# A hybrid decoder step on eight cores: eleven buffers instead of seven for cached keys and values

### What is the reference?

```python
def cross_attn(hn, k, v, w_q, w_xo):
    n, t, _ = hn.shape
    q = (hn @ w_q).reshape(n, t, X_HEADS, X_HEAD_DIM)
    s = jnp.einsum("bthd,bmhd->bhtm", q, k).astype(jnp.float32) * (X_HEAD_DIM ** -0.5)
    p = jax.nn.softmax(s, axis=-1).astype(v.dtype)
    o = jnp.einsum("bhtm,bmhd->bthd", p, v).reshape(n, t, D_MODEL)
    return o @ w_xo

    # in layer(), around it:
    merged = jax.nn.sigmoid(ga) * (y_a @ w_branch_a) + jax.nn.sigmoid(gb) * (y_b @ w_branch_b)
    h = x + merged @ w_mix_out
    h = h + cross_attn(rmsnorm(h, norm_x_g), k_mem, v_mem, w_q, w_x_out)
    h = h + jnp.square(jax.nn.relu(rmsnorm(h, norm_mlp_g) @ w_up)) @ w_down
```

### Which lines change?

There are eleven buffers for cached keys and values. The four new ones lie in an array KX of 8 KB for each partition, which is taken from the scratch for DMA descriptors: that is set to 8192 bytes (16384 when not set). They come first in the rotation, and their first loads wait for unit GB 15 in place of the first mix unit. The loads of blocks 4 to 10 wait for the first mix unit, and block i from 11 on for block i - 11. The wait for the stores of the convolution's state moves from block 0 to block 4, the first that uses an old buffer.

```diff
-NKV = 7
+NKV = 11
@@
-    nc = bass.Bass("TRN2", target_bir_lowering=False)
+    nc = bass.Bass("TRN2", target_bir_lowering=False, dynamic_dma_scratch_size=8192)
@@
+        KX = sb("KX", [P, 2048])
         kvr = [t[:, c:c + 512].bitcast(BF16) for t, c in (
-            (rbc, 0), (rbc, 512), (CA, 0), (CA, 512), (CA, 1024), (S, 1156), (S, 1668))]
+            (KX, 0), (KX, 512), (KX, 1024), (KX, 1536), (rbc, 0), (rbc, 512), (CA, 0), (CA, 512), (CA, 1024), (S, 1156),
+            (S, 1668))]
@@
             for i, u in enumerate(kv_units):
-                need = PE[kv_units[i - NKV]] if i >= NKV else PE["mix", 0]
+                need = PE[kv_units[i - NKV]] if i >= NKV else PE["GB", 15] if i < 4 else PE["mix", 0]
                 loads.append((need, PE[u], u[0], i))
@@
-                    if i == 0:
+                    if i == 4:
                         e.wait_ge(conv_out, 32)
```

### What did one profiled run look like?

One profiled execution on the slowest core, in us unless ns is written; L12 is line 12 of the kernel. 1 busy time (PEld: TensorE's weight loads), 2 busy tenths in 40 slices (PEclk: granted clock), 3 DMA queues, 4 the chain that ended last, 5 costly groups with the idle time before them and its releaser, 6 DMA issues.

```text
span 2335.4 us, 34625 instructions; the slowest of 8 cores (2321.1 to 2335.4 us)
## 1 busy us (share of the span) xinstructions
PE 2231.9 (96%) x15246; PEld 1369.3 (59%) x15246; DVE 641.5 (27%) x637; ACT 329.7 (14%) x488; POOL 149.0 (6%) x284
## 2 busy tenths in 40 slices
PE   4999999999999999989998999999999999999994
PEld 2656666666666656556665566666666666666662
DVE  1273333222223311224546211111111111111114
ACT  2520010100000022210115110001000110011110
POOL 0000000000000000122221000000000000000000
PEclk8999999999999999999999999999999999999997
DMA  8545545545455594789996343334333433343334
GB/s 207 134 82 102 97 85 99 92 75 92 75 94 94 119 222 73 121 131 147 163 155 103 73 73 72 58 70 73 70 59 71 73 68 61 71 73 66 61 55 162
DMA packets 51266, 226.01 MB, mean 97 GB/s; under 512 B 6192, under 2 KB 8624, under 8 KB 32304
## 3 DMA queue, kind: packets, MB, share of 16 engines
q0 software_dynamic: 40320, 189.06, 47.2%
q1 hardware_dynamic: 10800, 34.75, 4.5%
HBM read 400.63 MB, written 12.20 MB: 177 GB/s over the span
## 4 chain that ended last, share of the span: by engine, by line
PE 89%; DMA 6%; DVE 2%; issue 1%; ACT 1%; POOL 0%; DVEq 0%; SPq 0%; ACTq 0%; POOLq 0%
PE accA L563 40%; PE accB L563 40%; DMA Z<-xT 2%; DMA wbuf<-w_mix 1%; PE mb L678 1%; PE mb L666 1%; DMA CA<-cv 1%; PE accA L595 1%; DMA rbc<-ck 1%; PE accB L595 1%; DVE BIG L1361 1%; PE accB L827 1%; DMA rbc<-cv 1%; PE accA L827 1%; PE mb L739 0%
## 5 line engine op out<-in xcount | busy, mean ns | idle before, releaser
L563 PE MATMUL accB<-M,wbuf 128*128 128x384 bf16 x2208 | 369.2, 326 | 4.0 <-ACT M L1017 2.1
L563 PE MATMUL accA<-M,wbuf 128*128 128x384 bf16 x2208 | 369.2, 326 | 3.3 <-DMA wbuf<-w_mix 3.3
L563 PE MATMUL accB<-BIG,wbuf 128*128 128x384 bf16 (+1 forms) x1920 | 325.0, 328 | 0.0
L563 PE MATMUL accA<-BIG,wbuf 128*128 128x384 bf16 (+1 forms) x1920 | 322.6, 326 | 1.2 <-ACT sts L973 1.2
L563 PE MATMUL accB<-Z,wbuf 128*128 128x384 bf16 x1824 | 307.4, 329 | 0.0
L563 PE MATMUL accA<-Z,wbuf 128*128 128x384 bf16 x1824 | 304.9, 327 | 0.0
L563 PEld LDWEIGHTS accB<-M,wbuf 128*128 128x128 bf16 x2208 | 213.5, 98 | 143.9 <-issue 5.8
L563 PEld LDWEIGHTS accA<-M,wbuf 128*128 128x128 bf16 x2208 | 213.2, 98 | 141.4 <-issue 3.3
L563 PEld LDWEIGHTS accB<-BIG,wbuf 128*128 128x128 bf16 x1920 | 188.1, 98 | 127.7 <-issue 2.6
L563 PEld LDWEIGHTS accA<-BIG,wbuf 128*128 128x128 bf16 x1920 | 187.5, 98 | 126.7 <-issue 1.4
L563 PEld LDWEIGHTS accB<-Z,wbuf 128*128 128x128 bf16 x1824 | 178.8, 98 | 119.3 <-issue 4.5
(11 more groups left out here) (216 smaller groups left out, 1222.1 us busy)
## 6 DMA issues: line engine op xcount, KB each, us to landing
wbuf<-w_up POOLq DMA_DIRECT2D x32, 1024.0 KB, 8.2
wbuf<-w_down POOLq DMA_DIRECT2D x32, 1024.0 KB, 8.1
Z<-xT SPq DMA_DIRECT2D x16, 577.0 KB, 9.9
BIG<-xT SPq DMA_DIRECT2D x16, 576.0 KB, 34.4
y<-BIG SPq DMA_DIRECT2D x16, 576.0 KB, 5.3
wbuf<-w_cx POOLq DMA_DIRECT2D x8, 1024.0 KB, 9.9
wbuf<-w_v POOLq DMA_DIRECT2D x8, 1024.0 KB, 12.0
wbuf<-w_bu POOLq DMA_DIRECT2D x8, 1024.0 KB, 10.5
```

Source lines behind the costliest of these rows:

```text
L563: m = e.matmul(a[:, t, 0:w], lhsT=wb[:, k0 + k, col:col + P], rhs=src[:, k0 + k, t * NW:t * NW + w], start=(k == 0), stop=(k == nk - 1))
```

### How long did it take before?

| what | value |
|---|---|
| time, median of 3 | 2336.64 us (2336.48 to 2337.05) |
| profiled execution: span of its slowest core | 2335.4 us (the 8 cores: 2321.1 to 2335.4) |
| TensorE busy | 2231.9 us, 96% |
| VectorE, ScalarE, GpSimd busy | 27%, 14%, 6% |
| moved by the software queue (GpSimd's loads) | 189.06 MB, 47.2% of 16 engines |
| moved by the hardware queue (SyncE's) | 34.75 MB, 4.5% |
| mix stage | from 810 to 942 us |
| heads | from 942 to about 1290 us |

### What was predicted before the run?

TensorE, busy 96% of the span, was taken to bound the kernel. From 2336.6 us, 9 us less waiting in the heads and 7.5 us more in the mix stage gave 2335.1 us; predicted 2335 us, range 2328 to 2343.

### Did it help?

About level: a run takes 0.2% less time than it did.

The kernel with the change takes 2333.87 us, against 2338.76 us for the kernel before in the same comparison (medians). The ratio is 0.998, with a 95% interval of 0.9973 to 0.9987. So it is faster by 0.2%, about 5 us. The time lies inside the range of 2328 to 2343 us; the forecast gain was 1.5 us, counted from 2336.6 us. The ratio stands on the border between the two likeliest bands of the prediction, within 0.2% and faster by over 0.2%.

What follows compares the result with a forecast made beforehand.

Steps and rivals of the forecast that it cites:

- the two likeliest bands of the prediction: Whole kernel: within 0.2% of before, chance 0.37, and faster by over 0.2%, chance 0.33.
- the gain: Heads: deeper buffers remove 7 to 11 us, about 9, of TensorE's 11.4 us of waits for cached keys and values.
- the cost: Mix stage: four new loads, 1.05 MB, queued ahead of the fourth mix slab, make it land 7.5 us later.
- bounds of 4.9 and 10.7 us: Fourth mix slab's added delay: 4.9 us at all engines' 216 GB/s, 10.7 us at the software queue's 98 GB/s.
- I expect 7 to 11 us of these waits to go, about 9: Heads: of TensorE's 11.4 us of waits for cached keys and values, 7 to 11 us vanish.
- the loader that runs further ahead: Heads: the loader can run four units further ahead where it stood still for want of a free buffer.
- Half the scratch was free, as assumed: Loading engine: halving the scratch was taken to cost nothing, though no row could rule out that it is a limit.
- The way to the other side: Software queue keeps only its share, a second mix slab is late, heads regain only 7 us: 2341.5 us, slower.

### Why was the prediction right, and where its terms were off?

**The two effects were the right ones, and their sum is a small gain.** The prediction set a gain in the heads from deeper buffers against a later weight slab in the mix stage, and called the sum a wash, 2335 us, a gain of 1.5 us. The measured ratio is 0.998 (0.9973 to 0.9987), a gain of about 5 us. The main cause of the outcome is that the depth of eleven buffers takes some 10 us from the heads (346.7 to 336.2 us, median of the cores) and the four loads put ahead of the fourth mix slab give 8 us of it back (mix 129.1 to 137.4 us). The run that keeps the eleven buffers and only moves the four loads behind that slab shows both at once: mix 128.2 us, heads 335.4 us, and 2323.0 us against 2335.0 us of the kernel before beside it, ratio 0.9958.

That the time came so near to 2335 us owes something to luck. The sum was counted from 2336.6 us, while the kernel before took 2338.8 us beside the change; the gain was put too low; and the cost came out right although a part of it was not in the sum. Of the sign the prediction was no surer than its chances say, 0.33 for faster and 0.30 for slower.

**The cost was sized well, though its make-up was not.** The prediction took 7.5 us from bounds of 4.9 and 10.7 us, the added 1.05 MB over the rate of all DMA engines and over that of the software queue, which carries GpSimd's loads. Measured on the slowest cores, the wait for the slab grew by 6.0 us (3.29 to 9.30 us), and another 2.0 us came from the clock: the 48 matmuls after the longer wait took 9.95 us in place of 7.96 us, 4.1 us of them at a granted clock of 0.50. The clock was no term of the sum: the wait alone was 1.5 us less than the 7.5 us, and the clock made up for it. That the cost comes from the bytes ahead of the slab is shown by two runs beside the one above. With seven buffers, four of them loaded early, the slab is on time and the mix stage takes 128.2 us. With all eleven blocks loaded from the first mix unit on, the slab is up to 13.3 us late, the mix stage takes 141.9 us, and the kernel is at 1.0009 of before.

**The gain was under-sized.** The step that was off is "I expect 7 to 11 us of these waits to go, about 9", taken as the whole gain of the heads. The waits for cached keys and values went from 11.4 to 0.8 us on the slowest cores, so nearly all, and inside the 7 to 11 us; the heads became 12.2 us shorter there. A part of what is more than the waits is clock again: after the waits for the first values, 24 matmuls had taken 5.37 us at a granted clock of 0.50 in their first 2.6 us, 1.3 us more than the 4.06 us they take in other places.

Over the whole stage this part is larger. On the same matmuls TensorE is busy for 321.8 us of the heads before and for 317.5 us after (medians of the cores), so some 4 us of the gain are matmuls that ran faster; the granted clock stood at its lower level for 10 to 18 us of the heads before and for 3 to 8 us after. How much of that the waits for blocks bring about stays open, because some of these stretches lie at the end of the heads, after 1260 us. And the waits were read from one core alone: before, the cores wait for blocks 3.0 to 13.8 us, and those with the least, 3.0 to 4.1 us, still have heads of 343.1 to 343.5 us, 7 us over the median after. The reason for the gain was named loosely as the loader that runs further ahead. The rows show it more sharply: the block that TensorE waits for lands 12 to 13 us after its load is issued, and a 1 MB slab of output weights goes ahead of it. Seven ready blocks do not last that long, eleven nearly do: from the first use of a value to the landing it is 13.7 us before, of which seven blocks and the matmuls between them fill 9.4 us, and 15.0 us after, of which eleven and the first reloaded one fill 14.2 us.

**Depth, and not the early start.** The prediction gave the deeper rotation as the source of the gain, but the change also starts four loads early. With seven buffers, four of them loaded from the end of the gates on, the kernel took 0.9996 of before, its heads 343.4 us (336.2 us with the change), with 8.9 us of waits for blocks on its slowest core. The early start has a use of another kind: once there are eleven blocks, the mix stage is 137.4 us with it and 141.9 us when all wait for the first mix unit.

**Half the scratch was free, as assumed.** With the scratch halved alone the kernel took 1.0014 of before (0.9989 to 1.0038), the mix stage 128.2 us and the heads 346.3 us (129.1 and 346.7 us before). The run with seven buffers, four of them early, has half the scratch too, and its interval is narrower, 0.9985 to 1.0006. No smaller size was tried.

**The way to the other side did not come.** The prediction's way to 2341.5 us, slower, needed a second late slab. After the late one TensorE's blocks follow each other with no wait for a slab, and the DMA engines' share is 0.38 from 882 to 940 us. Not even the run whose slab was up to 13.3 us late had a second one. The 2341.5 us ask for a cost of 11.9 us, 1.2 us over the larger bound of 10.7 us, and for these no row was named.

### What carries over to other kernels?

A deeper buffer pays when its ready blocks outlast the time from the first release to the next landing, and that time includes whatever slab is queued ahead; here it was 14 to 15 us from the first use, and no depth but seven and eleven was run. Look for this at the start of each burst of use, when the loader has stood still with all its buffers full. Put first loads where the transfer engines have room: here the same four loads cost 8 us ahead of a slab that was already late, and nothing behind it (mix 128.2 us, and the kernel at 0.9958 of before in place of 0.998). When a wait is priced, look at the work behind it too, because a long one was paid again in clock here (2.0 us behind a wait of 9.3 us).

### What I had not expected of the hardware

- A wait of 9.30 us is followed by 4.1 us at a granted clock of 0.50, while a wait of 3.29 us in the same place was followed by 48 matmuls at a granted clock of 1.00, in 7.96 us.
- The heads differ more between cores than their equal work suggests, 343.1 to 354.0 us before. With deeper buffers they take 335.4 to 337.6 us on all cores, so the depth helps most on the cores that set the end.
- The same four loads, issued 26 us later (819 in place of 793 us), made the mix stage 4.5 us longer, although in the run with the later loads the DMA engines are busy for 7 tenths or more of every slice from 795 us on (the DMA view of that run, slowest core, 785 to 862 us in 40 slices, with the rates and the two queues):

```profile
DMA  0000479899998999999999999999999999999999
GB/s 9 0 0 0 43 145 149 136 171 158 177 161 259 302 251 294 240 201 212 195 227 258 264 259 245 264 275 252 260 246 248 242 247 270 265 257 253 250 247 230
...
q0 software_dynamic: 2031, 6.20, 50.3%
q1 hardware_dynamic: 2406, 9.43, 39.0%
```

  So a high busy share did not mean that no earlier load could find room: up to 808 us the engines move 136 to 177 GB/s, and later 195 to 302 GB/s, at much the same busy share. The room came from the other queue. By 862 us this run had moved 9.43 MB through SyncE's queue (the residual loads and one small store) and 6.20 MB through GpSimd's, the kernel with the change 7.79 and 7.05 MB. All eight cores of both agree: in the 70 us after the first mix slab is asked for, SyncE's queue comes to 9.40 to 9.57 MB against 7.78 to 7.82 MB, GpSimd's to 6.19 to 6.78 MB against 6.85 to 7.29 MB. With the four loads early the residual loads are held back; with the four later, the residual loads get ahead and the slab comes later. Why the queues shared the engines in this way was not tested.
